# Heads of stages in a one-core network kernel: table loads, order of memory heads, order of operand and weight chunks, moved projections, shorter setup

## What was changed

- **Table loads.** The loads written at the head of the delta stage, of the second gla stage, of latent, out, late projection, late attention, stick and late output stages go. Some stand earlier instead, at the end of the input stage and of the attention units.
- **Moved projections.** Five of the eight hgrn2 projections (q0, q1, f0, i0, i1) of each hybrid layer go from the delta stage, where they were float32 products between the small ones, to the end of the input stage, as split products. In the delta stage the 23 filler blocks from the product `n2_` to `wt` go, and three units remain.
- **Setup.** The first four weight slots are loaded ahead of most constants; nobody waits for all four at the stage's end. The rounded copies of constants move to the end of the first input stage.
- **Output stages.** In the diff layer the two memory heads, which need no norm, come first, in the product and in the weights. Products, operand splits and weight chunks take turns, and six chunk tiles stand in for four.
- **Arrival.** The stages without a residual to add split the operand ahead of the weight chunks. Input and glu stages get two and three extra chunk tiles at the head.
- **Stick stage.** Its four constants are made in the stage before.

```diff
+HGRN_UNITS = (("q", 0), ("q", 1), ("f", 0), ("i", 0), ("i", 1), ("f", 1), ("g", 0), ("g", 1))
+HGRN_EARLY = 5
...
+def out_order(kind):
+
+    return (6, 7, 0, 1, 2, 3, 4, 5) if kind == "diff" else tuple(range(KD))
...
     def first_loads(self, sp):
         for i in range(RING):
             self.load(sp, i)
-        for b in range(RING):
-            sp.wait_ge(self.chip.w_loaded[b], 16)
...
-    def __init__(self, chip, stream, u0, u1, tiles, group=0):
+    def __init__(self, chip, stream, u0, u1, tiles, group=0, head=()):
...
+    def place(self, c):
+        n, h = len(self.tiles), len(self.head)
+        return self.tiles[c] if c < n else self.head[c - n] if c < n + h else self.tiles[(c - n - h) % n]
+
+    def before(self, c):
+
+        n, h = len(self.tiles), len(self.head)
+        return None if c < n + h else c - n - h if c < 2 * n + h else c - n
...
     def tensor(self, pe):                      # Arrival
         for k in range(KD):
-            if self.sq:
+            if self.sq and self.added:
                 norm_sum(chip, pe, k, self.sq)
             ...
+            if self.sq and not self.added:
+                norm_sum(chip, pe, k, self.sq)
     def scalar(self, act, a):
-        split.scalar_chunks(act, GROUP)
+        if self.added:
+            split.scalar_chunks(act, GROUP)
         for k in range(KD):
             ...
-            if k == KD // 2:
+            if k == 0:
+                split.scalar_chunks(act, GROUP)
+            elif k <= GROUP:
+                split.scalar_chunks(act, min(GROUP + k, ready))
+            elif k == KD // 2:
                 split.scalar_chunks(act, 2 * GROUP)
...
def input_stage
-    u0, u1 = stream.units("misc", "dz1")
+    u0, u1 = stream.units("misc", "a%s%d" % early[-1])
-    split = Split(chip, stream, u0, u1, pairs_of(chip.t_r, DZS + 2 + KD, 4), group=GROUP)
+    split = Split(chip, stream, u0, u1, [(chip.t_r(i), chip.t_r(j)) for i, j in SPLITS], group=GROUP, head=pairs_of(chip.t_r, 50, 2))
...
+                if i == gates + 3:
+                    act.preload_act_table_set(EXP_LN)
+            if l == 0:
+                act.wait_ge(chip.const_loaded, 48)
+                a(act.activation(chip.decay_r, chip.c("decay"), ACT.Copy))
...
def delta_stage
-    u0, u1 = stream.units("ai0", "ag1")
+    u0, u1 = stream.units("a%s%d" % HGRN_UNITS[HGRN_EARLY], "ag1")
...
                 product("n2_", e, N16T, N16)
                 product("n2t_", e, N16, N16T)
-                meanwhile.tensor(pe, blocks=1)
...
                 product("c", e, N8, XT)
-                meanwhile.tensor(pe, blocks=2)
...
-            act.preload_act_table_set(EXP_LN)
             empty("gates", TINY[:, 0:32], view=lambda bank: bank[:, 0:32])
...
def late_out_stage
-    split = Split(chip, stream, u0, u1, pairs_of(chip.t_r, LSPLIT, 4), group=GROUP)
+    split = Split(chip, stream, u0, u1, pairs_of(chip.t_r, LSPLIT, 4) + pairs_of(chip.t_r, work + 2, 2), group=GROUP)
...
-            for h in range(KD + 2):
-                if h < nn:
-                    bank = chip.T.fill(pe)
-                    pe.wait_ge(chip.sem("sq_ready"), h + 1)
-                    pe.matmul(bank, chip.c("ones"), sq[h], start=True, stop=True).then_inc(chip.sem("t_ready"), 1)
-                if h >= 2:
...
+            for k in range(KD):
+                pe.wait_ge(chip.sem("x_lo"), k + 1)
+                for g, (bank, (_, b0, nk)) in enumerate(zip(banks, first)):
+                    split_passes(chip, pe, split, bank, b0, k, nk, (hi(k), lo(k)))
+                    if k < nn and g == min(k, 1):
+                        norm = chip.T.fill(pe)
...
-            act.preload_act_table_set(EXP_LN)
...
+            product(0)
+            split.vector_chunks(vec, 1)
+            for k in range(KD):
+                lo_part(chip, vec, k, chip.o(k), hi(k), lo(k))
+                if k + 1 < KD:
+                    product(k + 1)
+                split.vector_chunks(vec, min(GROUP + k, 2 * GROUP))
...
def setup_stage
+            stream.first_loads(sp)
             for a, b in ((0, o1), (o1 + w1, o2), (o3, CONST_COLS)):
-                sp.dma_start(chip.const[:, a:b], const_dram[:, a:b]).then_inc(chip.sem("const_in"), 16)
-            sp.wait_ge(chip.sem("const_in"), 48)
+                sp.dma_start(chip.const[:, a:b], const_dram[:, a:b]).then_inc(chip.const_loaded, 16)
             sp.wait_ge(chip.sem("mem_ready"), 16 * DEPTH)
-            stream.first_loads(sp)
...
-    chip.finish(chip.w_loaded)
+    chip.finish()
```

More of the change, by code:

```diff
@@ L37 @@
 ARENA = 56
+STICK_CONST = 54
 class Plan:
@@ L98, in layer_plan @@
         p.unit(f"dz{i}", "w_in", KD, cols(3000 + P * i))
-    for n in "iqfg":
-        for i in range(2):
-            p.unit(f"a{n}{i}", "w_in", KD, cols(256 * "qfig".index(n) + P * i))
+    for n, i in HGRN_UNITS:
+        p.unit(f"a{n}{i}", "w_in", KD, cols(256 * "qfig".index(n) + P * i))
     p.unit("bq", "w_in", KD, cols(1024))
@@ L162, in late_plan @@
     for i in range(KD):
-        p.unit(f"out{i}", "w_out", KD, cols(P * i))
+        start = len(p.blocks)
+        p.blocks += [("w_out", k * P, P, cols(P * i)) for k in out_order(kind)]
+        p.first[f"out{i}"] = len(p.units)
+        p.units.append((f"out{i}", start, KD))
     return p
@@ L564, in next_loads @@
             loads = sum(1 for i in range(RING, self.plan.slots) if i % RING == b)
-            sp.wait_ge(self.chip.w_loaded[b], 16 * (loads + 1))
+            sp.wait_ge(self.chip.w_loaded[b], 16 * (self.loaded + loads + 1))
     def loads(self, sp, u0, u1, split=None, ahead=0):
@@ L579, in arrived @@
         i = b // SLOT_BLOCKS
-        if i >= RING:
-            pe.wait_ge(self.chip.w_loaded[i % RING], 16 * (i // RING))
+        if i // RING + self.loaded > 0:
+            pe.wait_ge(self.chip.w_loaded[i % RING], 16 * (i // RING + self.loaded))
     def units(self, *names):
@@ L620, in last_chunk @@
         return max([c for c, (b, n) in enumerate(self.chunks) if b // SLOT_BLOCKS == slot], default=None)
+    def place(self, c):
[4 more added lines that the diff above has]
+        return None if c < n + h else c - n - h if c < 2 * n + h else c - n
     def until(self, made, u):
-        while made < len(self.chunks) and (made < len(self.tiles) or self.used[made - len(self.tiles)][0] <= u):
+        while made < len(self.chunks) and (self.before(made) is None or self.used[self.before(made)][0] <= u):
             yield made
@@ L638, in scalar_chunks @@
             self.stream.arrived(act, b)
-            if c >= len(self.tiles):
-                _, sem, count = self.used[c - len(self.tiles)]
+            if self.before(c) is not None:
+                _, sem, count = self.used[self.before(c)]
                 act.wait_ge(self.chip.sem(sem), count)
-            hi = self.tiles[c % len(self.tiles)][0][:, 0:n * P]
+            hi = self.place(c)[0][:, 0:n * P]
             act.activation(hi, self.stream.block(b, n), ACT.Copy).then_inc(self.chip.sem("hi_ready"), 1)
@@ L649, in vector_chunks @@
             b, n = self.chunks[c]
-            hi, lo = self.tiles[c % len(self.tiles)]
+            hi, lo = self.place(c)
             vec.wait_ge(self.chip.sem("hi_ready"), c + 1)
@@ L660, in block @@
             pe.wait_ge(self.chip.sem("lo_ready"), c + 1)
-        return [t[:, i * P:(i + n) * P] for t in self.tiles[c % len(self.tiles)]]
+        return [t[:, i * P:(i + n) * P] for t in self.place(c)]
     def done(self, ins, b):
@@ L875, in tensor @@
                 split_passes(chip, pe, self.split, bank, b0, k, nk, (self.hi(k), self.lo(k)))
+            if self.sq and not self.added:
+                norm_sum(chip, pe, k, self.sq)
     def scalar(self, act, a):
         chip, split, sq = self.chip, self.split, self.sq
-        split.scalar_chunks(act, GROUP)
+        ready = len(split.tiles) + len(split.head)
+        if self.added:
+            split.scalar_chunks(act, GROUP)
         for k in range(KD):
@@ L891, in scalar @@
                 act.activation(self.plain(k), chip.x(k), ACT.Copy, scale=self.gain(k)).then_inc(chip.sem("f_ready"), 1)
-        split.scalar_chunks(act, GROUP + len(split.tiles))
+        split.scalar_chunks(act, max(ready, GROUP + len(split.tiles)))
         if sq:
@@ L908, in vector @@
                     summed(vec.tensor_tensor(chip.x(k - 1), chip.x(k - 1), src(k - 1), ALU.add), chip.sem("res_ready"))
-            if k < GROUP:
+            if self.added and k < GROUP:
                 split.vector_chunks(vec, k + 1)
@@ L915, in vector @@
                                          ALU.mult, ALU.subtract).then_inc(chip.sem("x_lo"), 1)
-                if i == KD // 2:
+                if i == 0:
+                    split.vector_chunks(vec, GROUP)
+                elif i <= GROUP:
+                    split.vector_chunks(vec, min(GROUP + i, ready))
+                elif i == KD // 2:
                     split.vector_chunks(vec, 2 * GROUP)
-        split.vector_chunks(vec, GROUP + len(split.tiles))
```

(63 more changed lines are left out.)

129 lines of the change are left out of this document (56 added, 73 removed).

## The computation

```python
def first_block(x, ...):                       # two layers
    for l in range(DEPTH):
        h = rms_norm(x, pre_mix_g[l])
        z = h @ w_in[l]                        # columns for four mixers a, b, c, d
        (a_q, a_f, a_i, a_g, b_q, ..., c_q, c_kv, c_kr, d_q, d_k, d_v, d_beta, d_a, d_z) = split_columns(z)
        o_a = hgrn2_mixer(a_q, a_f, a_i, a_g, ...)
        o_b = gla_mixer(...); o_c = mla_mixer(...)
        o_d = gdn_mixer(d_q, d_k, d_v, d_beta, d_a, d_z, ...)    # chunked gated delta rule
        x = x + rms_norm(jnp.concatenate([o_a, o_b, o_c, o_d], -1) @ w_out[l], post_mix_g[l])
        h = rms_norm(x, pre_ffn_g[l])
        x = x + rms_norm(conv_glu_ffn(h, ...), post_ffn_g[l])

def second_block(x, mem, ...):                 # layer 0 "diff", layer 1 "stick"
    ...
            o = (rms_norm_2(o, a_subln[l]) * (1.0 - lambda_init)).reshape(B, S, DIFF_W)   # diff only
            om = memory_attention(qm, mem, i, ...)
            y = jnp.concatenate([o, om], axis=-1) * jax.nn.silu(gate)
            x = x + y @ a_w_out[l]
```

## Baseline

| | |
|---|---|
| measured, median of 3 | 2355.86 us (2354.54 to 2357.97) |
| profiled execution, own time / span | 2351.73 us / 2349.9 us |
| TensorE (PE) busy | 2212.0 us (94%) |
| VectorE (DVE) busy | 1190.6 us (51%) |
| ScalarE (ACT) busy | 906.2 us (39%) |
| mean granted TensorE clock | 0.978 of full |

### Profiler output for the unedited kernel

How to read it: one execution, slowest core, us unless ns; L and a number is a source line. 1 busy time by engine, 2 the same in 40 slices (tenths; PEclk the granted TensorE clock), 3 DMA queues, 4 the chain that set the end, 5 groups by cost and what they waited for, 6 DMA issues and landing times. The chain is left out here.

```text
span 2349.9 us, 35192 instructions
## 1 busy us (share of the span) xinstructions
PE 2212.0 (94%) x14460; PEld 1541.0 (66%) x14460; DVE 1190.6 (51%) x2045; ACT 906.2 (39%) x1611; POOL 46.1 (2%) x36
## 2 busy tenths in 40 slices
PE   6999999899999999999998999999999988999998
PEld 4664444488888776544446888886776556886556
DVE  4633444566662285333446666524537764444444
ACT  4423235433333353223344333334346553424452
POOL 2000001000000020000010000000000000000000
PEclk8999999999999999999999999999999989999899
DMA  4101111122222220111112222212321102222000
GB/s 176 54 21 55 55 37 46 62 90 90 102 87 99 90 72 20 38 55 55 40 47 73 94 90 90 107 72 94 110 72 55 37 19 90 90 90 90 19 1 36
DMA packets 23919, 159.78 MB, mean 68 GB/s; under 512 B 3024, under 2 KB 3664, under 8 KB 4944
## 3 DMA queue, kind: packets, MB, share of 16 engines
q1 hardware_dynamic: 23760, 157.53, 18.8%
HBM read 155.43 MB, written 2.10 MB: 67 GB/s over the span
## 5 line engine op out<-in xcount | busy, mean ns | idle before, releaser
L652 DVE TENSOR_TENSOR arena_r<-ring,arena_r 128x512 fp32r<-128x512 f32 x428 | 297.6, 702 | 475.4 <-ACT arena_r L643 471.0
L643 ACT ACTIVATE arena_r<-ring 128x512 fp32r<-128x512 f32 x428 | 266.9, 632 | 637.1 <-PE banks L693 601.0
L691 PE MATMUL banks<-oT_r,arena_r 128*128 128x512 f32 x1024 | 424.4, 414 | 19.0 <-DVE arena_r L914 14.4
L693 PE MATMUL banks<-oT_r,arena_r 128*128 128x512 f32 x1024 | 407.5, 398 | 0.0
L692 PE MATMUL banks<-hT_r,arena_r 128*128 128x512 f32 x928 | 369.0, 398 | 0.0
L727 PE MATMUL banks<-hT,ring 128*128 128x512 f32 x544 | 262.6, 611 | 0.0
L691 PE MATMUL banks<-arena_r,arena_r 128*128 128x512 f32 x592 | 238.7, 403 | 13.4 <-DVE arena_r L683 10.8
L692 PE MATMUL banks<-arena_r,arena_r 128*128 128x512 f32 x624 | 246.1, 394 | 0.0
L691 PEld LDWEIGHTS banks<-oT_r,arena_r 128*128 128x128 f32 x1024 | 194.4, 190 | 78.4 <-DVE arena_r L914 17.0
L693 PE MATMUL banks<-arena_r,arena_r 128*128 128x512 f32 x592 | 233.0, 394 | 0.0
L693 PEld LDWEIGHTS banks<-oT_r,arena_r 128*128 128x128 f32 x1024 | 194.1, 190 | 46.6
(11 more groups left out here) (392 smaller groups left out, 2937.5 us busy)
## 6 DMA issues: line engine op xcount, KB each, us to landing
ring<-weights SPq DMA_DIRECT2D x142, 1024.0 KB, 4.7
xT<-x_features SPq DMA_DIRECT2D x2, 1024.0 KB, 6.2
arena<-memory SPq DMA_DIRECT2D x2, 1024.0 KB, 4.8
y_features<-xT SPq DMA_DIRECT2D x8, 256.0 KB, 2.0
const<-constants SPq DMA_DIRECT2D x1, 1088.0 KB, 7.7
const<-constants SPq DMA_DIRECT2D x1, 512.0 KB, 8.4
arena<-positions SPq DMA_DIRECT2D x1, 256.0 KB, 2.7
small<-small_vectors SPq DMA_DIRECT2D x2, 68.5 KB, 6.4
```

The source lines that it names most:

```text
L643: act.activation(hi, self.stream.block(b, n), ACT.Copy).then_inc(self.chip.sem("hi_ready"), 1)
L652: vec.tensor_tensor(lo[:, 0:n * P], self.stream.block(b, n), hi[:, 0:n * P].bitcast(F32), ALU.subtract).then_inc(self.chip.sem("lo_ready"), 1)
L691: pe.matmul(out, w_hi, hi, start=k == 0, stop=False)
L693: ins = pe.matmul(out, w_lo, hi, start=False, stop=k == nk - 1)
```

## Measured

The kernel now needs 1.7% less time.

The kernel after takes 2316.89 us (median of 4, 2311.85 to 2319.24); the kernel before, on the same chips, 2356.22 us. The ratio is 0.9828, with a 95% interval of 0.9814 to 0.9842: 39 us less (37 to 44). The forecast was 2330 us, in a range of 2312 to 2350.

A forecast was written before the change was run, and what follows sets the result against it. TensorE, busy in 94% of the span, was taken to bound the kernel. Start 8, output stages 7, table loads 9, input stage's end 4, moved projections -2: 26 us off, 2330 us, 2312 to 2350 in 8 of 10 cases.

The forecast's parts named there:

- the moved projections: Hybrid layers' input and delta stages: 14 us less TensorE work against 16 us of exposed waits, a net loss of 2 us.
- the table loads: Stage heads: fourteen loads of 1.28 us leave, half of them counted on TensorE's path, 9 us off.
- the start: Before the first split pass: weights ahead of constants, no common wait and the operand split first take 8 us off.
- the output stages: Waits for operand remainders, 10.8 us, mostly from too few chunk tiles: six tiles and memory heads first give 7 us.
- the input stage's end: Two waits of 7.0 us at the input stage's end: moved projections hide the convolutions' tail, about 4 us off.
- The strongest way to the other side: Delta stage: evacuations bound the small products, the 23 blocks were free, the move costs about 34 us; time about 2362 us.

## Looking back

### Why the prediction had the direction and not the size

**The main cause.** No single part made the 39 us. Run alone on top of the kernel before, the dropped and moved table loads gave 11.1 us, the projections moved from the delta to the input stage 8.8 us, the stick stage's constants 7.9 us, the shorter setup 5.6 us and the new output stages 3.7 us: 37.1 us together. What they share is that TensorE, 94% busy before, waited at heads of stages or did work that has a cheaper form: in the two traces its idle time fell from 137.9 to 121.6 us and its busy time from 2212.0 to 2195.9 us. The forecast was 26 us. It missed 15 us in two places, 7 in the moved projections and 8 in the stick stage, and 2 in the table loads; it took 6 us too many for the start and the output stages, so that part of the errors cancelled by luck. The granted clock differs between these kernels (0.974 to 0.979 in the mean, 0.977 before; 0.001 goes with about 2 us), so each of these figures holds a few us of clock.

**The moved projections: the step that failed is a term that was mis-sized.** It priced a filler block at 0.87 us, from a row of fillers behind the delta stage's last norm, set 14 us of cheaper split blocks against 16 us of waits that would come into the open, and gave 4 us for the input stage's end: 2 us in all. Alone the move gave 8.8 us. A filler block alone between two small products held TensorE for 1.05 us, two in a row for 1.92 us, so the 23 blocks between them cost 23 us a layer and not 20. And without them the small products waited 1.5 and 0.8 us only, and 4.0 us at the stage's end where it was 0.9: 5.4 us in the first layer and 4.0 us in the second, not 8. The 2 us a layer at the end of the input stage came as forecast (the wait fell from 3.3 to 1.3 us). So the first layer wins 6.9 us by split blocks, 3 by fewer changes between products, 2 at the input's end, and loses 5.4: 6.5 us; the second wins 8.3 us by the same sum. In the traces the input, delta and first gla stages fell by 6.7 and 7.9 us. The timed gain is smaller than the two together, as the kernel ran at a lower clock elsewhere: its trace has 127 us at 1.2 GHz against 103 us before, and all five executions had a granted clock of 0.973 to 0.976, against 0.977 in the median before. The lower clock goes with the move; by what it comes stays open.

**That the split form is what pays** was shown by the same move with unsplit products: 17 us slower than the split move, 8 us slower than leaving the projections where they were. Its blocks took 0.86 us each in the input stage, 0.17 us more than split ones, which is 14 of the 17 us. The place alone is worth little by the sums above; the 8 us go with the lowest granted clock of all these kernels, 0.972 to 0.974. The strongest way to the other side, a delta stage bound by its evacuations, was wrong: a TensorE row of 544 small products ran through in 16.3 us. The forecast did not work out the 34 us that it gave for this; 80 split blocks at 0.69 us against 34 unsplit ones at 0.87 us make 26 us, before any wait.

**The stick stage: the step that was missing.** The forecast had no term for it beyond a share of a table load. With its constants made a stage earlier and the mask product in bf16, and the load kept, the kernel was 7.9 us faster. The 48 mask products, 128 columns each, fell from 312 to 223 ns; 3.4 us of that is the operand type. The head's wait fell from 3.05 to 1.23 us, but TensorE's idle time in the stage by 0.8 us only. Nearly 5 us came from the clock: the head no longer ran at the lower level, which had been granted there for 13.7 us before. The change of operand type stands in the kernels, and the sum left it out; the gain in clock no row of the forecast showed.

**Table loads: about right, with some luck.** One takes 1283 ns in every trace; half of fourteen were taken to be on TensorE's path, without saying which, 9 us. The trace has fifteen, and six are clearly on the path: with these edits alone TensorE's idle time fell by 0.8 to 1.4 us in each of six late stages, by 7.2 us in all seven. The loads of the hybrid layers gave nothing beyond the noise, that of the second gla stage 0.0 us. The timed 11.1 us hold some 4 us more that go with the granted clock, 0.979 in the mean against 0.977 before. The page "ScalarE: Activation LUTs" of the Trainium skill, section "What ACT_TABLE_LOAD costs", gives about 1283 ns for the load and about 2.66 us, with the drain, for every switch to another set. The trace agrees with the first, 1283 ns in every load; the idle time saved in a late stage, 1.0 us in the mean, is nearer to it than to the second.

**The start: right, a little large.** 8 us were forecast. The first split pass came 7.3 us earlier with the new setup alone, 0.9 us went back at the end of the first input stage, and 5.6 us were timed.

**The output stages: the reading of the wait failed.** The forecast took 10.8 us of waits for operand remainders to be a shortage of chunk tiles, and gave 7 us. Two of these waits, 4.4 and 5.6 us, are the heads themselves: the product, its rounding and its remainder have to be made one after the other before TensorE has an operand. More tiles don't touch that. Alone the new stages gave 3.7 us; the head waits, now 4.6 and 4.3 us, were still there. Without the table load too, as in the kernel after, they are 3.6 and 3.1 us. What went instead were a wait for weight chunks (2.4 us) and one for squares (3.2 us) in the diff stage, and five of about 0.8 us came in.

### What to carry to other kernels

Price a filler where it stands: a block between small products cost 1.05 us, the same block in a run 0.87 us, and taking it out pays if the products behind it have their operands ready. A table load at a stage's head cost TensorE 0.8 to 1.4 us of waiting in six of seven late stages (at the head of the diff projections the first weight chunks stood behind it), and none in the diff output and second gla stages; look at each head. Where several edits act in one stage, a comparison of the two whole traces credits the parts wrongly (it had 4 to 6 us for loads that gave 11 alone). Run one part at a time on top of the old kernel, and read the granted clock beside each time: 0.003 less of it took about 6 us off the gain of the moved projections.

### What the runs showed of the hardware that was not expected

- A 128-column product with fp32r operands took 295 ns of recorded time at the full clock, the same with bf16 operands 223 ns. Four in a row took 0.66 us in the kernel before and 0.40 us with bf16 operands, so from start to start 0.12 against 0.06 us. For 512 columns a split pass with fp32r runs at 0.23 us from start to start.

```profile
2216.07 0.66 PE L2885 MATMUL banks<-arena_r 128*128 128x128 f32 x4
```

```profile
2212.23 0.40 PE L2894 MATMUL banks<-sbmask_b,eye_b 128*128 128x128 bf16 x4
```

- A float32 block of 512 columns alone between 64x64 products cost about 0.19 us more than in a row: 1.05 against 0.86 us.
- The time at the lower clock level moves from stage to stage between kernels that don't differ there: one latent stage took 57.9 us at a granted 1.00 and 64.5 us at 0.89. What decides it was not tried.
